# A ten-place ring for the expert weights, four neighbouring rows per partition for gate and up, and a rearranged router

## The chip, the cores and the metric

One core of a Trainium2 chip runs the whole layer. The metric is device time in microseconds (us): the median of several executions, and for the profile one execution whose instructions and transfers were recorded. Engines are TensorE (PE, matmuls; PEld its weight loads), VectorE (DVE), ScalarE (ACT), GpSimd (POOL) and SyncE (SP), which issues nearly all transfers. 16 DMA engines carry them.

## The reference

One layer: a mixer (gated DeltaNet and a convolution branch) and then a mixture of experts over 256 tokens of width 1024, all in float32. The part that matters here, shortened:

```
def moe_ffn(hn, w_router, b_router, w_gate_up, b_gate_up, w_down, b_down):
    logits = tokens @ w_router + b_router
    top_vals, top_idx = lax.top_k(logits, TOP_K)          # 4 of 32 experts
    gates = jax.nn.softmax(top_vals)
    ...
    def expert_block(args):
        xb, e = args
        gu = xb @ w_gate_up[e] + b_gate_up[e]             # 1024 x 2048
        gate = jnp.minimum(gu[:, :D_FF], SWIGLU_LIMIT)
        up = jnp.clip(gu[:, D_FF:], -SWIGLU_LIMIT, SWIGLU_LIMIT)
        act = (up + 1.0) * gate * jax.nn.sigmoid(SWIGLU_ALPHA * gate)
        return act @ w_down[e] + b_down[e]                # 1024 x 1024
    ...
reference: h = h + mixer(rms_norm(h)); h = h + moe_ffn(rms_norm(h)); out = rms_norm(h)[:, N_META:]
```

The kernel reads the weights of all 32 experts once, 12 MB each.

## The kernel before

The mixer comes first. Its weights pass in groups of 2 MB through two buffers (`mix_w`); its tensors lie in parts of `ring`, which later holds expert weights. The mixer ends in four output tiles (`out_tile(t, c)`: token half t, column half c, weights in groups 12 and 13), which VectorE adds to `acc` (`add_out`).

Then the router: squares and root of each token half, `normed` tokens `hN`, turned by TensorE (`turn_router`), scaled into `hn2T`, multiplied by `wr` (`logits`), and the top four by VectorE (`choose`). Position products (`tris`, `msk`) give each token its slot in its expert; `tab` holds slots and gates. `keep_warm` issues matmuls whose result nobody uses.

An expert is worked in a block of 64 tokens (`SLOTS`), 33 blocks in all: at place `WIDEPOS` of the order stands the expert with the most tokens, and it gets two blocks. A block on TensorE: `gate_up` (four quarters of 8 products with 512 columns, 64 instructions, each float32 product being two), the turning of its result (`turn_gu`, line 1039), the gather of the next block's tokens (by a one-hot matrix `oh`), and `down` (32 instructions, in two halves). The result is scattered back and added to `acc`.

The weights lie in `ring`, 20 MB: gate and up for two experts (8 MB each, four transfers), and down for one (4 MB, two transfers). Each transfer is 2 MB, 16 KB per partition. SP issues them in program order and waits, before each, until the matmuls that used the place have been done (`m_gu`, `m_y`). For an expert at place p it issues gate and up of p, then down of p - 1; from place 29 on, down first (`DOWN_FIRST`). `expert_of` reads the order, which VectorE works out (`s_ord`). For the two-block expert, `down` of the first block is put off until the second block's gate and up are through:

```
if n == WIDEPOS + 1:
    down(MAIN, n - 1, 16 * (p + 1), lambda: None)
...
def next_down(p, at):
    for q in range(FT // 4):
        sp.wait_ge(m_y, (FT // 4) * last_block(p - 1) + (q + 1))
        load_down(at, q)
```

## Time and profile before

| | |
|---|---|
| Median of 3 runs | 1280.29 us (1275.31 to 1281.44) |
| The profiled execution | 1281.44 us |
| Its span, first to last instruction | 1279.6 us |
| TensorE busy | 1218.0 us (95%), 5860 instructions |
| VectorE busy | 470.5 us (37%) |
| ScalarE busy | 163.7 us (13%) |
| Read from HBM | 434.35 MB, 340 GB/s over the span |

TensorE's matmuls overlap and their ends are modelled, so a busy share of 95% doesn't say that it is the limit. The page also cuts the span into 40 slices of 32 us each. The mixer takes about eight of them, the router one, the experts the rest.

### The profile page before, as it was taken

To read this page: it belongs to the slowest core of one execution; us is meant where nothing else is said; L and a number is where in the kernel's file an instruction comes from. 1 tells how busy PE (TensorE), PEld (TensorE's weight loads), DVE (VectorE), ACT (ScalarE), POOL (GpSimd) and SP (SyncE) were. 2 spreads that over 40 slices of the span, in tenths; PEclk is the share of its full clock that TensorE was granted. 3 is DMA by queue.
4 is the path that set the end of the run, shared out by engine and by line. 5 is a ranking of instruction groups with operands and counts; after the bars stand their busy time and mean duration, and the time that the engine had idled before them with its cause. 6 is when DMAs were issued, how large, how long until landed. Compare 5 with 4: busy or idle time off the path is not lost.

```text
span 1279.6 us, 14228 instructions
## 1 busy us (share of the span) xinstructions
PE 1218.0 (95%) x5860; PEld 580.6 (45%) x5860; DVE 470.5 (37%) x1004; ACT 163.7 (13%) x309; POOL 7.6 (1%) x27
## 2 busy tenths in 40 slices
PE   8999999999999999998999999999998999989996
PEld 6887888875533333333333333333333333333332
DVE  2685787251533322333222222332222223332223
ACT  2232100311201100110000001111000010110102
POOL 2000000000000000000000000000000000000000
PEclk8989989999999999999999999999999999999999
DMA  5323211195999999999998799999999999999993
GB/s 184 132 84 114 67 67 66 67 375 228 392 419 427 419 428 427 428 426 429 428 426 364 324 426 427 428 428 426 428 428 427 427 428 427 427 424 376 429 426 136
DMA packets 45059, 436.39 MB, mean 341 GB/s; under 512 B 6026, under 2 KB 6251, under 8 KB 20379
## 3 DMA queue, kind: packets, MB, share of 16 engines
q1 hardware_dynamic: 44850, 435.31, 81.9%
q8 instruction: 48, 0.79, 0.3%
q10 hardware_dynamic: 136, 0.10, 0.1%
q14 instruction: 25, 0.20, 0.0%
HBM read 434.35 MB, written 1.05 MB: 340 GB/s over the span
## 4 chain that ended last, share of the span: by engine, by line
PE 66%; DMA 28%; DVE 3%; ACT 1%; issue 1%; SPq 0%; DVEq 0%; ACTq 0%
PE psum L713 63%; DMA ring<-in_w_down 28%; PE psum L1039 1%; PE psum L1011 1%; DVE ring L1388 1%; PE psum L1017 1%; DMA acc<-in_x 0%; PE psum L734 0%; DVE ring L1249 0%; DVE acc L1554 0%; ACT ring L512 0%; DVE acc L1649 0%; DVE ring L1245 0%; PE psum L769 0%; DVE work L1535 0%
## 5 line engine op out<-in xcount | busy, mean ns | idle before, releaser
L713 PE MATMUL psum<-ring,work 128*64 128x512 f32 (+1 forms) x3192 | 701.8, 594 | 35.0 <-DMA ring<-in_w_down 32.5
L713 PEld LDWEIGHTS psum<-ring,work 128*64 128x64 f32 (+1 forms) x3192 | 234.2, 137 | 477.6 <-issue 463.5
L713 PE MATMUL psum<-ring 128*128 128x256 f32 (+7 forms) x1016 | 233.3, 387 | 3.6 <-DVE ring L1381 2.7
L1527 DVE COPY work<-psum 128x512 f32<-128x512 f32 x33 | 22.8, 692 | 497.9 <-PE psum L713 497.9
L713 PEld LDWEIGHTS psum<-ring 128*128 128x128 f32 (+1 forms) x1016 | 183.1, 196 | 47.9 <-issue 17.5
L713 PE MATMUL psum<-work 128*128 128x64 f32 (+4 forms) x928 | 186.7, 474 | 4.8 <-DVE work L1345 2.9
L713 PEld LDWEIGHTS psum<-work 128*128 128x128 f32 (+4 forms) x928 | 79.0, 169 | 68.5 <-issue 59.8
L1554 DVE TENSOR_TENSOR acc<-acc,psum 128x1024 f32<-128x1024 f32 x66 | 77.4, 1213 | 5.1 <-PE psum L713 5.1
L659 ACT ACTIVATE work<-psum 128x512 f32<-128x512 f32 x33 | 19.7, 598 | 364.5 <-PE psum L713 364.5
L1522 DVE TENSOR_TENSOR work<-psum,gain 128x512 f32<-128x512 f32 x34 | 23.5, 692 | 104.3 <-PE psum L1011 104.3
L679 ACT ACTIVATE work<-psum 128x512 f32<-128x512 f32 x33 | 19.7, 597 | 296.8 <-PE psum L713 296.8
L1535 DVE TENSOR_TENSOR work<-psum,tabE 128x512 f32<-128x512 f32 x62 | 39.9, 686 | 37.0 <-PE psum L1039 37.0
L1317 DVE SCALAR_TENSOR_TENSOR ring<-ring,dwc 128x256 f32<-128x256 f32 x120 | 50.1, 479 | 0.8
L1039 PEld LDWEIGHTS psum<-ident,work 128*128 128x128 f32 x264 | 28.3, 141 | 25.5 <-issue 24.3
L675 ACT ACTIVATE work<-work 128x512 f32<-128x512 f32 x33 | 20.8, 632 | 146.3 <-DVE work L1538 146.3
L1039 PE MATMUL psum<-ident,work 128*128 128x128 f32 x264 | 36.3, 280 | 0.2 <-DVE work L1527 0.2
L1011 PEld LDWEIGHTS psum<-ident,work 128*128 128x128 f32 x136 | 14.3, 141 | 29.2 <-issue 27.6
L671 ACT ACTIVATE work<-psum 128x512 f32<-128x512 f32 x34 | 20.3, 598 | 40.8 <-PE psum L713 40.6
L1011 PE MATMUL psum<-ident,work 128*128 128x128 f32 x136 | 22.3, 286 | 1.5 <-ACT work L671 1.5
L1543 DVE SCALAR_TENSOR_TENSOR work<-work 128x512 f32<-128x512 f32 x33 | 22.9, 693 | 1.1
L1547 DVE TENSOR_TENSOR work<-work 128x512 f32<-128x512 f32 x33 | 22.8, 691 | 1.1
L1517 DVE TENSOR_SCALAR work<-iota,tabE 128x128 f32<-128x128 f32 (+1 forms) x64 | 21.8, 341 | 0.0
(222 smaller groups left out, 417.6 us busy)
## 6 DMA issues: line engine op xcount, KB each, us to landing
ring<-in_w_gate_up SPq DMA_DIRECT2D x128, 2048.0 KB, 25.4
ring<-in_w_down SPq DMA_DIRECT2D x64, 2048.0 KB, 22.4
ring<-in_w_in SPq DMA_DIRECT2D x6, 2048.0 KB, 9.0
ring<-in_w_merge SPq DMA_DIRECT2D x4, 2048.0 KB, 8.0
ring<-in_w_out SPq DMA_DIRECT2D x2, 2048.0 KB, 10.7
ring<-in_w_conv_out SPq DMA_DIRECT2D x1, 2048.0 KB, 7.8
ring<-in_w_dn_out SPq DMA_DIRECT2D x1, 2048.0 KB, 8.3
acc<-in_x SPq DMA_DIRECT2D x1, 1024.0 KB, 5.6
```

The source lines that it names most:

```text
L675: nc.scalar.activation(sg[:, :, :], tS[:, :, 0, :], ACT.Sigmoid, scale=1.702).then_inc(S["sig"][0], 1)
L713: return nc.tensor.matmul(o, l, r, start=a, stop=z, **kw)
L1011: last = nc.tensor.transpose(pb[4][:, j * P:(j + 1) * P], xt[:, j * P:(j + 1) * P], ident[:, :])
L1039: last = nc.tensor.transpose(pb[2 + b][:, (f % 4) * P:(f % 4 + 1) * P], gu_s[:, f * P:(f + 1) * P], ident[:, :])
L1317: ins = V.scalar_tensor_tensor(out=ucT[:, c, :], in0=src, scalar=w, in1=ucT[:, c, :], op0=ALU.mult, op1=ALU.add)
L1517: V.tensor_scalar(og[:, t, :].rearrange("p (a s) -> p a s", a=2), row.unsqueeze(1).to_broadcast([P, 2, SLOTS]), slot, gate, ALU.is_equal, ...
L1522: V.tensor_tensor(dst.rearrange("p (c j) s -> p j c s", c=2), pb[4].rearrange("p (j c s) -> p j c s", c=2, s=SLOTS), gain.rearrange("p (c ...
L1527: V.tensor_copy(gu_s[:, 512:1024].rearrange("p (four c) -> p four c", c=P), pb[1].rearrange("p (c four) -> p four c", c=P)).then_inc(S["ev ...
L1535: V.tensor_tensor(tS[:, f, :, :], pb[2 + b].rearrange("p (f g s) -> p f g s", f=FT // 2, g=2), bias[:, f, :].unsqueeze(3).to_broadcast([P, ...
L1543: V.scalar_tensor_tensor(out=hid[:, :, :], in0=tS[:, :, 1, :], scalar=1.0, in1=tS[:, :, 0, :], op0=ALU.add, op1=ALU.mult).then_inc(S["a"][ ...
L1547: V.tensor_tensor(hid[:, :, :], hid[:, :, :], sg[:, :, :], ALU.mult).then_inc(S["hid"][0], 1)
L1554: V.tensor_tensor(a, a, psum[:, b:b + 2, :], ALU.add).then_inc(S["add"][0], 1)
```

## The change

The ring becomes ten places of 2 MB (`place`) that are used in the order of the loads: part i = 6 p + part of expert p goes to place i mod 10, parts 0 to 3 being gate and up, 4 and 5 down. Gate and up are read four neighbouring rows per partition. From the third expert on, one transfer loads two parts, 4 MB with 32 KB per partition, and signals once (`signals`, `landed`); for the first two experts each part is still its own transfer of 2 MB. A load waits until the part ten back (for a pair: the later of the two) has been used. Down follows its own expert's gate and up. `WIDEPOS` is 14, and `down` is no longer put off there. The loads ahead of the first block stand at other points of the mixer's end; `yT`, `hn2T` and `wr` move from `ring` to `work`.

The router turns the tokens before the root is known (the root scales the logits), between the output tiles, a half at a time; the top-four mask is one compare and one reduce; the gates are worked out behind the first gather; the first gather gives turned tokens at once. At the end the Sqrt table is loaded in the last block.

```diff
-WIDEPOS = 12
-DOWN_FIRST = E - 4
+WIDEPOS = 14
+PARTS = 6
+PLACES = 10
...
+        CHUNK = 4 * D
+        place = [ring[:, at * CHUNK:(at + 1) * CHUNK] for at in (0, 1, 2, 3, 8, 9, 4, 5, 6, 7)]
...
+        def chunk(p, part):
+
+            return PARTS * p + part
+
+        def signals(p, part):
+
+            return p < 2 or part >= 4 or part % 2 == 0
+
+        def landed(eng, p, part):
+
+            i = chunk(p, part)
+            if signals(p, part):
+                times = sum(signals(*divmod(j, PARTS)) for j in range(i % PLACES, i + 1, PLACES))
+                eng.wait_ge(s_part[i % PLACES], 16 * times)
...
+            def load(p, part, e):
+                i = chunk(p, part)
+                if part < 4 and p < 2:
+                    rows4 = w_gate_up[0][e].rearrange("(q p k) n -> q p k n", p=P, k=4)[part // 2]
+                    dst = place[i % PLACES].rearrange("p (k n) -> p k n", k=2)
+                    sp.dma_start(dst, rows4[:, 2 * (part % 2):2 * (part % 2) + 2, :]).then_inc(s_part[i % PLACES], 16)
+                    return
+                if part < 4:
+                    at = CHUNK * (0, 1, 2, 3, 8, 9, 4, 5, 6, 7)[i % PLACES]
+                    src = w_gate_up[0][e].rearrange("(q p k) n -> q p (k n)", p=P, k=4)[part // 2]
+                    sp.dma_start(ring[:, at:at + 2 * CHUNK], src).then_inc(s_part[i % PLACES], 16)
+                    return
+                src = w_down[0][e].rearrange("(q p k) n -> q p (k n)", p=P, k=4)[part - 4]
+                sp.dma_start(place[i % PLACES], src).then_inc(s_part[i % PLACES], 16)
...
-            for q in (0, 1):
-                load_gate_up(0, 0, q)
+            load(0, 0, 0)
+            load(0, 1, 0)
             sp.wait_ge(s_og, 2)
             sp.dma_start(mix_group(12)[1], mix_group(12)[0]).then_inc(s_mixw[0], 16)
+            load(1, 3, 1)
             sp.wait_ge(s_cb, KT)
             sp.dma_start(mix_group(13)[1], mix_group(13)[0]).then_inc(s_mixw[2], 16)
-            for q in (2, 3):
-                load_gate_up(0, 0, q)
+            load(0, 2, 0)
+            load(0, 3, 0)
+            sp.wait_ge(s_ab2, KT)
+            load(1, 2, 1)
+            load(0, 5, 0)
             sp.wait_ge(s_yv, KT)
-            load_gate_up(1, 1, 0)
-            sp.wait_ge(s_wo, 3)
-            load_gate_up(1, 1, 1)
+            load(1, 0, 1)
+            sp.wait_ge(s_wo, 2)
+            load(1, 1, 1)
             sp.wait_ge(s_wo, 4)
-            load_gate_up(1, 1, 2)
-            for q in range(FT // 4):
-                load_down(0, q)
-            sp.wait_ge(s_lg, NT)
-            load_gate_up(1, 1, 3)
-
-            def next_gate_up(p, at):
-                for q in range(KT // 2):
-                    sp.wait_ge(m_gu, (KT // 2) * last_block(p - 2) + (q + 1))
-                    load_gate_up(at, p % 2, q)
-
-            def next_down(p, at):
-                for q in range(FT // 4):
-                    sp.wait_ge(m_y, (FT // 4) * last_block(p - 1) + (q + 1))
-                    load_down(at, q)
-
+            load(0, 4, 0)
+
+            def next_load(p, part, e):
+                last = part if p < 2 or part >= 4 else part + 1
+                used, its_part = divmod(chunk(p, last) - PLACES, PARTS)
+                if its_part < 4:
+                    sp.wait_ge(m_gu, 4 * last_block(used) + its_part + 1)
+                else:
+                    sp.wait_ge(m_y, 2 * last_block(used) + its_part - 3)
+                load(p, part, e)
+
+            next_load(1, 4, 1)
+            next_load(1, 5, 1)
             sp.wait_ge(s_ord, 3)
-            before = 1
+
+            def all_parts(n):
+                e = expert_of(sp, n)
+                for part in (0, 2, 4, 5):
+                    next_load(position(n), part, e)
+
             for p in range(2, E):
-                at = expert_of(sp, last_block(p))
-                if p > DOWN_FIRST:
-                    next_down(p - 1, before)
-                next_gate_up(p, at)
-                if p <= DOWN_FIRST:
-                    next_down(p - 1, before)
-                before = at
+                all_parts(last_block(p))
...
+                if n >= NB - 1:
+                    nc.scalar.activation(st[:, 31:32], eps[:, 0:1], ACT.Sqrt)
...
-                nc.scalar.activation(st[:, 31:32], eps[:, 0:1], ACT.Sqrt)
...
+            def turn_router(t, ks):
+
+                pe.wait_ge(s_wov, NT * (ks[-1] // 4) + t + 1)
+                rows_ = acc[:, t, :].rearrange("p (q c four) -> p q four c", four=4, c=P)
+                for k in ks:
+                    last = nc.tensor.transpose(turned(t, k), rows_[:, k // 4, k % 4, :], ident[:, :])
                 last.then_inc(s_r5, 1)
...
             out_tile(0, 0)
-            out_tile(0, 1)
-            out_tile(1, 0)
-            turn_router(0)
-            out_tile(1, 1)
-            logits(0)
-            turn_router(1)
-            keep_warm(3, 2 * P, 5)
-            logits(1)
-            keep_warm(5, 2 * P, 5)
-
-            pe.wait_ge(s_msk, 4)
-            mm(pb[0][:, 0:E], tris[:, :], msk[:, 0, :])
-            mm(pb[0][:, E:2 * E], tris[:, :], msk[:, 1, :], True, False)
+            out_tile(1, 0, {2: lambda: turn_router(0, range(4))})
+            out_tile(0, 1, {2: lambda: turn_router(1, range(4))})
+            out_tile(1, 1, {2: lambda: turn_router(0, range(4, KT)), 5: first_logits})
+            logits(1, range(4))
+            keep_warm(1, P, 3)
+            turn_router(1, range(4, KT))
+            keep_warm(3, P, 5)
+            pe.wait_ge(s_hv, KT // 2 + 4)
+            pe.wait_ge(s_r6, 2)
+            logits(1, range(4, KT))
+            keep_warm(7, P, 5)
+
+            pe.wait_ge(s_msk, 2)
+            mm(pb[0][:, 0:E], tri[:, :], msk[:, 0, :])
+            mm(pb[0][:, E:2 * E], tri[:, :], msk[:, 1, :], True, False)
             mm(pb[0][:, E:2 * E], ones[:, :], msk[:, 0, :], False, True).then_inc(s_pos, 1)
             for t in range(NT):
                 last = mm(pb[3][0:E, 0:P], msk[:, t, :], ones[:, :], t == 0, t == NT - 1)
             last.then_inc(s_pos, 1)
-            keep_warm(5, 2 * P, 5)
+            keep_warm(2, P, 5)
...
+                    landed(pe, p, q)
+                    w2 = place[chunk(p, q) % PLACES].rearrange("p (k n) -> p k n", k=2)
...
-                if n == WIDEPOS:
-                    turn_gathered(MAIN, n + 1)
-                else:
-                    down(MAIN, n, 16 * (p + 1), lambda: turn_gathered(MAIN, n + 1))
+                down(MAIN, n, p, lambda: turn_gathered(MAIN, n + 1))
...
-            gather(MAIN, 0)
-            turn_gathered(MAIN, 0)
+            wait(pe, MAIN, "oh", 0, NT)
+            for k in range(KT):
+                for t in range(NT):
+                    last = mm(pb[4][:, k * SLOTS:(k + 1) * SLOTS], hN[:, t, k * P:(k + 1) * P], oh[:, t, :], t == 0, t == NT - 1)
+            last.then_inc(m_ga, 1)
...
-                for k in range(TOPK):
-                    idx = topf[:, t, k:k + 1]
-                    if k == 0:
-                        step(V.tensor_scalar(msk[:, t, :], iota[:, 0:E], idx, None, ALU.is_equal))
-                    else:
-                        settle()
-                        ins = V.scalar_tensor_tensor(out=msk[:, t, :], in0=iota[:, 0:E], scalar=idx, in1=msk[:, t, :],
-                                                     op0=ALU.is_equal, op1=ALU.add)
-                        if k < TOPK - 1:
-                            step(ins)
-                        else:
-                            ins.then_inc(s_msk, 1)
+                step(V.tensor_tensor(cmp, iota[:, 0:E].unsqueeze(1).to_broadcast([P, TOPK, E]),
+                                     topf[:, t, 0:TOPK].unsqueeze(2).to_broadcast([P, TOPK, E]), ALU.is_equal))
+                settle()
+                V.tensor_reduce(msk[:, t, :], cmp.rearrange("p k e -> p e k"), mybir.AxisListType.X, ALU.add).then_inc(s_msk, 1)
...
             add_out(0, 0)
+            v.wait_ge(s_wr, 32)
+            v.wait_ge(s_r5, 1)
+            scaled(0, 0, 4)
+            add_out(1, 0)
+            v.wait_ge(s_r5, 2)
+            scaled(1, 0, 4)
             add_out(0, 1)
+            roots(0)
+            v.wait_ge(s_r5, 3)
+            scaled(0, 4, 8)
             normed(0)
-            add_out(1, 0)
-            scaled(0)
-            add_out(1, 1)
-            normed(1)
             v.wait_ge(s_const, 7)
             choose(0)
-            scaled(1)
+            add_out(1, 1)
+            v.wait_ge(s_r5, 4)
+            scaled(1, 6, 8)
+            roots(1)
             choose(1)
...
+            V.tensor_tensor(xg, pb[4].rearrange("p (k s) -> p k s", k=KT), gain, ALU.mult).then_inc(m_xg, 1)
```

SP, from the first expert loads to the first expert whose place in the order is read. Names are destination, source, partitions and elements. Before:

```order
L374 DMA ring<-in_w_gate_up 128x4096 x2
L407 DMA ring<-in_w_out 128x8x512
L409 DMA ring<-in_w_out 128x8x512
L374 DMA ring<-in_w_gate_up 128x4096 x5
L379 DMA ring<-in_w_down 128x4096 x2
L374 DMA ring<-in_w_gate_up 128x4096
L286 TENSOR_LOAD order
```

The same stretch of SP in the changed kernel, with the first expert behind it:

```order
L399 DMA ring<-in_w_gate_up 128x4096 x2
L435 DMA ring<-in_w_out 128x8x512
L399 DMA ring<-in_w_gate_up 128x4096
L438 DMA ring<-in_w_out 128x8x512
L399 DMA ring<-in_w_gate_up 128x4096 x3
L407 DMA ring<-in_w_down 128x4096
L399 DMA ring<-in_w_gate_up 128x4096 x2
L407 DMA ring<-in_w_down 128x4096 x3
L305 TENSOR_LOAD order
```

Ten loads of 2 MB stand ahead of the first block in both; the last two down loads of the new order wait for block 0.

TensorE, from the last output tile to the first block. `psum<-ring 128x512` before, `psum<-ring,work 128x512` after, are output tiles, 128x32 the logits and positions, `psum<-early` the unused matmuls, `64x512` with `ring` the first `gate_up`. Before:

```order
L713 MATMUL psum<-ring 128x512 x8
L713 MATMUL psum<-ring 128x32 x8
L969 MATMUL psum<-ident,work 128x128 x8
L713 MATMUL psum<-early 128x256 x3
L713 MATMUL psum<-ring 128x32 x8
L713 MATMUL psum<-early 128x256 x5
L713 MATMUL psum<-msk,early 128x32 x3
L713 MATMUL psum<-early,msk 32x128 x2
L713 MATMUL psum<-early 128x256 x5
L713 MATMUL psum<-work 64x512 x4
L1011 MATMUL psum<-ident,work 128x128 x4
```

TensorE in the changed kernel, from within the last output tile to the first gather:

```order
L733 MATMUL psum<-work 128x32 x8
L733 MATMUL psum<-ring,work 128x512 x3
L733 MATMUL psum<-work 128x32 x4
L733 MATMUL psum<-early 128x128
L992 MATMUL psum<-ident,acc 128x128 x4
L733 MATMUL psum<-early 128x128 x3
L733 MATMUL psum<-work 128x32 x4
L733 MATMUL psum<-early 128x128 x7
L733 MATMUL psum<-msk,early 128x32 x3
L733 MATMUL psum<-early,msk 32x128 x2
L733 MATMUL psum<-early 128x128 x2
L733 MATMUL psum<-work 128x64 x16
```

The logits of the first half moved into the last tile, half of the second half's logits ahead of its second turn, the unused matmuls are fewer columns, and the gather is 16 products of 64 columns in place of four of 512 and four transposes.

## Rows read from the trace of the kernel before

**Rows 1.** The page's 40 slices: granted clock in tenths, DMA rate.

```profile
PEclk8989989999999999999999999999999999999999
GB/s 184 132 84 114 67 67 66 67 375 228 392 419 427 419 428 427 428 426 429 428 426 364 324 426 427 428 428 426 428 428 427 427 428 427 427 424 376 429 426 136
```

**Rows 2.** Chain of waits, 1010 to 1130: start us, us, what.

```profile
1071.54 25.49 DMA ring<-in_w_down
...
1100.90 25.48 DMA ring<-in_w_down
```

**Rows 3.** Stretches: length, busy by engine (instructions), last three clock, DMA share, GB/s.

```profile
10.00:14.00 4.00, 3.29 (x18) 2.31 (x17) 2.40 (x6) 0.66 (x2) 0.00 (x0) 1.00 1.05 387
...
300.00:310.00 10.00, 10.00 (x25) 4.50 (x24) 1.76 (x4) 1.02 (x3) 0.00 (x0) 1.00 0.02 7
...
690.00:720.00 30.00, 26.94 (x129) 10.79 (x128) 8.18 (x15) 2.59 (x5) 0.00 (x0) 1.00 0.87 359
720.00:740.00 20.00, 20.00 (x98) 7.31 (x98) 7.49 (x14) 2.10 (x4) 0.00 (x0) 1.00 0.67 258
...
1010.00:1120.00 110.00, 102.75 (x482) 35.79 (x478) 29.43 (x55) 10.31 (x20) 0.00 (x0) 1.00 1.01 427
1150.00:1165.00 15.00, 13.49 (x64) 4.90 (x66) 3.10 (x8) 0.60 (x1) 0.00 (x0) 1.00 0.81 308
...
1250.00:1255.00 5.00, 5.00 (x24) 1.53 (x21) 0.69 (x1) 0.60 (x1) 0.00 (x0) 1.00 0.96 403
1255.00:1260.00 5.00, 5.00 (x27) 2.03 (x27) 4.42 (x7) 1.50 (x3) 0.00 (x0) 1.00 0.11 46
```

**Rows 4.** TensorE's timeline, last blocks: start us, us, line, operation, count.

```profile
1227.89 1.10 PE L1039 MATMUL psum<-ident,work 128*128 128x128 f32 x8
...
1254.78 1.09 PE L1039 MATMUL psum<-ident,work 128*128 128x128 f32 x8
...
1263.29 3.65 PE L713 MATMUL psum<-ring,work 128*64 128x512 f32 x16
```

**Rows 5.** SP's timeline near the two-block expert: start us, us, issues.

```profile
700.91 10.63 SPq L374 DMA_DIRECT2D ring<-in_w_gate_up  x4
727.86 4.51 SPq L379 DMA_DIRECT2D ring<-in_w_down  x2
```

**Rows 6.** TensorE's timeline, router and first blocks.

```profile
310.29 1.04 PE L969 MATMUL psum<-ident,work 128*128 128x128 f32 x8
311.16 8.74 PE L713 MATMUL psum<-ring 128*128 128x512 f32 x32
...
323.95 1.94 PE L713 MATMUL psum<-ring 128*128 128x32 f32 x16 [0.33 <-DVE ring L1427]
...
328.11 0.85 PE L713 MATMUL psum<-msk,early 128*128 128x32 f32 x6
...
336.09 13.95 PE L713 MATMUL psum<-ring,work 128*64 128x512 f32 x64
...
366.13 13.95 PE L713 MATMUL psum<-ring,work 128*64 128x512 f32 x64
```

**Rows 7.** VectorE's timeline, the second token half's choice.

```profile
325.93 0.19 DVE L1433 TENSOR_TENSOR lg<-psum,brt 128x32 f32<-128x32 f32 x1 [2.13 <-PE psum L713]
...
327.23 0.83 DVE L1448 SCALAR_TENSOR_TENSOR msk<-iota,topf,msk 128x32 f32<-128x32 f32 x3
```

**Rows 8.** Groups of TensorE by shape: count, busy us, mean ns, idle before.

```profile
L713 PE MATMUL psum<-work 128*128 128x64 f32 x304 | 40.0, 292 | 1.9 <-DVE work L1345 1.9
```

**Rows 9.** DMA rate in 40 slices of 1.25 us, 695 to 745.

```profile
GB/s 406 328 184 79 0 184 210 393 433 419 433 419 433 433 433 433 433 419 446 419 446 315 26 0 0 0 0 223 341 433 426 393 328 341 419 446 419 406 433 419
```

**Rows 10.** The page's DMA issues: count, KB each, median us to landing.

```profile
ring<-in_w_gate_up SPq DMA_DIRECT2D x128, 2048.0 KB, 25.4
```

**Rows 11.** ScalarE in the timeline of the end.

```profile
1270.47 1.28 ACT L694 ACT_TABLE_LOAD   x1 [2.82 <-issue]
1271.87 1.04 ACT L697 ACTIVATE work<-acc 128x1024 f32<-128x1024 f32 x1
```

More of the change, by code:

```diff
@@ L963, in out_tile @@
                 last.then_inc(s_wo, 1)
-            def turn_router(t):
-                pe.wait_ge(s_r4, t + 1)
-                for k in range(KT):
-                    last = nc.tensor.transpose(turned(t, k), hN[:, t, k * P:(k + 1) * P], ident[:, :])
-                last.then_inc(s_r5, 1)
-            def logits(t):
-                pe.wait_ge(s_wr, 32)
-                pe.wait_ge(s_r6, 4 * (t + 1))
-                pe.wait_ge(s_hv, KT // 2 + t + 1)
-                for k in range(KT):
-                    last = mm(pb[2 + 2 * t][:, 0:E], hn2T[:, k, t * P:(t + 1) * P], wr[:, k, :], k == 0, k == KT - 1)
-                last.then_inc(s_lg, 1)
@@ new lines, in logits, with first_logits @@
+            def logits(t, ks):
+                for k in ks:
+                    last = mm(pb[2 + 2 * t][:, 0:E], hn2T[t, k // 4][:, k % 4, :], wr[:, k, :], k == 0, k == KT - 1)
+                if ks[-1] == KT - 1:
+                    last.then_inc(s_lg, 1)
+            def first_logits():
+                pe.wait_ge(s_wr, 32)
+                pe.wait_ge(s_hv, KT // 2 + 3)
+                logits(0, range(KT))
+            out_tile(0, 0)
+            out_tile(1, 0, {2: lambda: turn_router(0, range(4))})
@@ L1040, in turn_gu, with down @@
                     last.then_inc(S["t"][0], 1)
-            def down(S, n, arrived, between):
+            def down(S, n, p, between):
                 wait(pe, S, "hid", n)
@@ L1073, in expert @@
                 p = position(n)
[L1074 to L1076 removed]
+                gate_up(MAIN, n, p, xg)
                 if n > 0:
@@ L1486, in _, with one_hot @@
-            settle()
-            v.wait_ge(s_tab, 2)
+            normed(1)
+            v.wait_ge(s_pos, 1)
+            V.tensor_tensor(tab[:, :, 2 * FT:2 * FT + NT].rearrange("p e t -> p t e"), pb[0][:, 0:NT * E].rearrange("p (t e) -> p t e", t=NT),
+                            msk[:, :, :], ALU.mult).then_inc(s_msk, 1)
+            v.wait_ge(s_msk, 3)
+            v.wait_ge(s_tab, 2)
+            def one_hot(S, n, row):
+                for t in range(NT):
+                    V.tensor_scalar(oh[:, t, :], row, table(n)[:, 2 * FT + t:2 * FT + t + 1], None, ALU.is_equal).then_inc(S["oh"][0], 1)
@@ L1490, in _, with gated_one_hot @@
+            def gated_one_hot(S, n, row):
+                for t in range(NT):
+                    V.tensor_scalar(og[:, t, :].rearrange("p (a s) -> p a s", a=2), row.unsqueeze(1).to_broadcast([P, 2, SLOTS]),
+                                    table(n)[:, 2 * FT + t:2 * FT + t + 1], table(n)[:, 2 * FT + NT + t:2 * FT + NT + t + 1],
+                                    ALU.is_equal, ALU.mult).then_inc(S["oh"][0], 1)
             gain = gain2[:, :].unsqueeze(2).to_broadcast([P, KT, SLOTS])
```

194 lines of the change are left out of this document (87 added, 107 removed).

## The prediction

> **What bounds the kernel now.** I read the page's slices first. From slice 9 on the transfers run near 428 GB/s and TensorE is granted its full clock, the 2.4 GHz level; slices 9, 10, 22, 23, 37 and the last are lower [rows 1]. So two clocks run against each other: weights arriving, and blocks of matmuls using them. The chain of waits inside a late stretch gives the first: the wait for `in_w_down` begins at 1071.54 and again at 1100.90, so an expert takes 29.36 us there [rows 2]. That is six transfers of 2 MB, 4.893 us each, at 428.6 GB/s, with the DMA share at 1.01 [rows 3]. TensorE's timeline gives the second: the first transposes of two neighbouring blocks, `L1039`, start 26.89 us apart [rows 4]. There are 33 blocks, since one expert is given two, but only 32 loads: 33 x 26.89 = 887 us against 32 x 29.36 = 940 us. The transfers are the longer of the two, and every idle microsecond of the DMA after the ring is full counts until TensorE becomes late.
>
> Where the DMA idles is in the table of stretches. It moves 7 GB/s in 300 to 310, when all that may be loaded was loaded; 359 and 258 in 690 to 740; 308 in 1150 to 1165 [rows 3]. Against 428 the second is worth 4.8 + 7.9 = 12.7 us and the third 4.2 us. The queue's timeline shows the second's cause: it issues four gate/up transfers up to 711.5 and then only at 727.86 a down transfer [rows 5]. SP works in order, and there it waits until the second block of the two-block expert gives the one down buffer back; the gate/up behind it wait too. The weights are all in at about 1255.5 (403 GB/s up to 1255, 46 in the five us behind) [rows 3], the last matmul of the last down ends at 1263.29 + 3.65 = 1266.94 [rows 4], and the span ends at 1279.6.
>
> **The start.** Ten transfers, 20 MB, may land before the first block in either kernel; then a place must be given back. In the changed kernel they are asked for from 259 us on as before, the last (`load(0, 4, 0)`) after the last output tile, and all are in some 6 us later. So the DMA then stands idle until the first quarter of block 0 is used: prefetching earlier is worth nothing by itself, and what counts is when block 0 starts, S. Before, S = 336.09 [rows 6].
>
> The router moves S. The output tiles end at 318.0 now: 311.16 + 8.74, less the 16 logit products of 1.9 that stand in the same row [rows 6]. The change takes 8 transposes (1.04) from ahead of the last tile, puts 12 among the tiles (1.5) and the first 16 logit products (1.94, the row at 323.95), so the tiles end at 320.5. Behind them come: half the second tile's logits 1.0, filler 0.25, four transposes 0.65, the scaling shared by VectorE and ScalarE 0.6, the other logits 1.0; together 3.5. The choice took 327.23 + 0.83 - 325.93 = 2.13 [rows 7]; one compare and one reduce for four dependent steps leave about 1.6. Then the position products 0.85 [rows 6] and two short table and one-hot steps 0.8, with 0.4 of filler in front of the gather: 7.2 so far. The gather now makes 16 turned products, 32 passes of 64 columns; that shape takes 40.0 / 304 = 0.131 each [rows 8], 4.2 in all, and no copy and turn follow. Last come the counts, the turned gates and two ScalarE copies, 1.6, over which the 0.7 of `xg` lies. S = 320.5 + 13.0 = 333.5, only 2.6 earlier. If the small products did not overlap, at that row's 0.292 each, S would be 338.7; without the fillers it would be 332.
>
> **The stream from there.** The first refill flows 1.4 after the quarter's end: the issue stands at 727.86 [rows 5], and in slices of 1.25 us the first bytes after the gap are in the one from 728.75, half filled [rows 9]. A quarter of gate/up takes 3.5 (13.95 for four [rows 6]), so restart is S + 4.9. Left are 62 transfers of 2 MB and 60 of 4 MB. The price of a packet follows from two rows: with 2 KB packets (`in_w_in`) 387 GB/s [rows 3], that is 5.42 us for 2 MB, 64 packets per DMA engine; with 16 KB packets 4.893, 8 per engine. The difference, 0.527 over 56 packets, is 9.4 ns a packet. Eight fewer packets make a 4 MB transfer 9.786 - 0.075 = 9.71 us, 0.8% less; all 60 give 4.5 us. The bounds: nothing (9.79), or what two more such steps would give (9.6); upward no row reaches, since bigger packets were never slower here.
>
> The Trainium skill, "DMA: Bandwidth & Descriptors", section "Anatomy of one DMA", gives a fit of 2.0 us plus bytes / 436e3 for one transfer (its path is another issuer's). By it a pair of 2 MB made one would save 2.0 us, an estimate of 120 us over 60 pairs. The row does not bear this out as a cost per transfer: 4.893 us for 2 MB is under the 6.8 of the fit, as several are in flight (25.4 us from issue to landing, five of them [rows 10]).
>
> Stalls, with the ring full at S. A 4 MB load needs two places back and lands as one. Expert 2's first pair waits for block 0's four quarters, S + 14.0 + 1.4, when the DMA is free at S + 14.7: 0.7 lost. Its second pair waits for block 0's whole down, S + 26.2 + 1.4, DMA free at 25.1: 2.5 lost. Block 1 starts 30.0 behind block 0 (366.13 - 336.09 [rows 6]), so expert 3's second pair waits until 30.0 + 26.9 + 1.4 = 58.3 against 56.8: 1.5 lost. After that TensorE gains 29.2 - 26.9 = 2.3 on each expert and no place is late. Sum 4.7. The two final-norm rows add 1.2.
>
> The two-block expert, now at 14. Expert 3's gate/up is in at S + 58.3 + 9.7 = 68.0, its down 9.8 later, and eleven experts of 2 x 9.71 + 2 x 4.893 = 29.2 and the norm rows' 1.2 follow: expert 14's down lands at S + 400. Block 14 starts at S + 30.0 + 13 x 26.89 = 379.6 and wants that down at 402, so TensorE has just caught up. The ring is in order of use, so nothing waits behind a buffer that is held longer. The tightest load is expert 17's second pair: fourteen parts of 4.86 lie between, so the DMA comes to it at S + 468, and its places, expert 15's down, are back at S + 379.6 + 3 x 26.9 + 1.4 = S + 461.7. Six us to spare; the 12.7 are gone. TensorE then lags by about 25 and has caught up by expert 26.
>
> All weights in: S + 4.9 + 62 x 4.893 + 60 x 9.71 + 1.2 + 4.7 = S + 896.8 = 1230.3.
>
> **The end.** The last pair lands 9.8 before that. TensorE has its two quarters left (7.0), then the 13.1 from the end of gate/up to the end of down (26.89 less 13.95, plus 0.2 for the landing): the last matmul ends at 1230.3 - 9.8 + 20.2 = 1240.7. With 2 MB loads it would be 3.5 earlier; that is the price of landing as one. Behind it stood 1279.6 - 1266.94 = 12.7; the Sqrt table load (1270.47, 1.28 [rows 11]) moves under the last down, where ScalarE waits anyway, and the first Square can start 1.3 earlier: 11.4. Span 1252.1. The profiled execution was 1.84 longer than its span and 1.15 above the median of the runs, so the forecast is 1253 us, 2.1% less. Check against the gaps: 12.7 + 4.2 + 4.5 + 1.3 = 22.7, the remaining 4 or 5 from the start and the end of the stream.
>
> **Rivals.**
> 1. *Packets give nothing, or part of a gap stays.* 9.79 per pair is +4.5; half the old gap near the two-block expert +6: 1258 to 1268. For it: the six us to spare hang on S + 400 and 26.9, and nothing in the trace shows a 32 KB packet.
> 2. *TensorE becomes the bound*, if the pairs go much faster. Blocks alone end at S + 30.0 + 32 x 26.89 = 1224, and 1224 + 11.4 + 0.7 = 1236. Against it: the rate is flat at 427 in a full stretch and near it in all full slices [rows 1, 3]. The fixed cost that the Trainium skill gives (same page and section), were it real here, would end at this number.
> 3. *The order does not do what it says*: the ring still runs dry by 12 to 17 us (the two old gaps return), 1266 to 1276, within 0.5% at its end.
> 4. *Slower*: four neighbouring rows in one packet stream worse than two. Mechanism: all of the 60 pairs, from block 0 to the end, each x longer. It decides at 27 / 60 = 0.45 us a pair, 10.16 us, or 413 GB/s. The farthest row, the 387 GB/s of 2 KB packets, would give 10.84 and 1320. Against it: the only two sizes seen rise with size.
>
> **How the numbers follow.** Forecast 0.64 (1246 to 1261, from S 332 to 338.7 and 9.6 to 9.79 a pair), rival 1 0.17, rival 2 0.07, rival 3 0.07, rival 4 0.05. The range reaches to rival 2's foot and through rival 1: 1237 to 1270. A measurement of this kernel tells about 0.5% from no change, 6.4 us. Faster by more: 0.64 + 0.17 + 0.07 and half of rival 3, 0.91; within: the other half and a little of rival 4, 0.05; slower: 0.04.
>
> **What would show it.** In the profile after: no dip of the GB/s slices between about 355 us and the end; 4 MB loads with 32 KB packets at about 432 GB/s for those alone; first gate/up matmul near 333; waits for gate/up, not down, on TensorE in the last six experts and near expert 14; the last matmul some 10 us behind the last byte. The forecast is wrong if the slices after the two-block expert dip, if a full stretch shows under 425 GB/s, if a block takes over 27 us, or if S is later than 339.

## The result and the profile after

The changed kernel takes 1264.69 us (median of 4 runs, 1260.95 to 1269.56) against 1280.87 for the kernel before on the same chip: a ratio of 0.9897, 95% interval 0.9864 to 0.9929. The forecast was 1253. The gain is 1.0% where 2.1% was forecast. The sign is right, and the time lies inside the forecast range.

The profiled execution took 1264.52 us, its span 1262.8. Its slices and its DMA issues on the page (beside [rows 1, 10]; the last number of an issue is the median us to landing):

```profile
PEclk8989998999989999999999999999999999999999
...
GB/s 187 134 71 129 68 68 67 67 382 419 217 373 385 427 427 432 431 429 430 428 430 429 428 426 394 431 430 429 434 430 430 428 430 427 431 431 428 430 425 128
...
ring<-in_w_gate_up SPq DMA_DIRECT2D x60, 4096.0 KB, 31.4
ring<-in_w_down SPq DMA_DIRECT2D x64, 2048.0 KB, 29.6
ring<-in_w_gate_up SPq DMA_DIRECT2D x8, 2048.0 KB, 17.4
```

The two old gaps (364 and 324; 376) are gone and full slices stand near 430 rather than 428. What is left: a low stretch from slice 11 to 13, and 394 in slice 25, behind the two-block expert. The table of stretches resolves them (columns as in [rows 3]: the last three are granted clock, DMA share, GB/s):

```profile
325.00:330.00 5.00, 4.49 (x34) 3.48 (x34) 3.72 (x19) 0.64 (x2) 0.00 (x0) 0.91 0.01 3
330.00:335.00 5.00, 5.00 (x20) 1.50 (x18) 4.61 (x15) 0.00 (x0) 0.00 (x0) 0.75 0.00 0
335.00:340.00 5.00, 5.00 (x26) 1.72 (x24) 0.00 (x0) 0.00 (x0) 0.00 (x0) 1.00 0.93 331
...
360.00:365.00 5.00, 5.00 (x10) 1.11 (x11) 2.48 (x7) 0.60 (x1) 0.00 (x0) 0.50 1.00 423
...
345.00:405.00 60.00, 58.80 (x253) 19.84 (x253) 16.58 (x33) 5.39 (x10) 0.00 (x0) 0.94 0.93 373
750.00:790.00 40.00, 40.00 (x190) 13.80 (x186) 8.19 (x15) 3.89 (x7) 0.00 (x0) 1.00 0.96 397
850.00:1210.00 360.00, 352.02 (x1622) 122.39 (x1619) 102.58 (x189) 33.92 (x63) 0.00 (x0) 0.99 1.00 430
...
1235.00:1240.00 5.00, 5.00 (x26) 2.03 (x24) 1.44 (x3) 0.60 (x1) 0.00 (x0) 1.00 0.62 262
...
1238.00:1239.00 1.00, 1.00 (x8) 0.44 (x5) 0.31 (x1) 0.00 (x0) 0.00 (x0) 1.00 0.58 246
...
1240.00:1241.00 1.00, 1.00 (x6) 0.20 (x2) 0.97 (x3) 0.00 (x0) 0.00 (x0) 1.00 0.04 16
```

Against 430 the stretch 345 to 405 loses 60 x 57 / 430 = 8.0 us and 750 to 790 loses 3.1. At the full rate the bytes would end at about 1238.05 (262 / 430 of the last five us). This reckoned point is what "last byte" means below, in every run. In fact the end trails: the engines are only 0.58 busy in 1238 to 1239, and the last bytes come between 1240 and 1241. TensorE's timeline (start us, us, work; the bracket is the wait ahead of it):

```profile
323.67 3.68 PE L733 MATMUL psum<-work 128*128 128x64 f32 x32
...
329.00 15.65 PE L733 MATMUL psum<-ring,work 128*64 128x512 f32 x64 [0.51 <-ACT work L724]
...
641.99 8.78 PE L733 MATMUL psum<-ring,work 128*64 128x512 f32 x32 [1.98 <-DMA ring<-in_w_gate_up]
671.22 7.09 PE L733 MATMUL psum<-ring,work 128*64 128x512 f32 x32 [0.43 <-DMA ring<-in_w_gate_up]
...
769.03 3.65 PE L733 MATMUL psum<-ring,work 128*64 128x512 f32 x16
...
773.20 17.39 PE L733 MATMUL psum<-ring,work 128*64 128x512 f32 x80
...
1230.48 7.09 PE L733 MATMUL psum<-ring,work 128*64 128x512 f32 x32 [2.11 <-DMA ring<-in_w_gate_up]
...
1243.51 3.65 PE L733 MATMUL psum<-ring,work 128*64 128x512 f32 x16 [0.56 <-ACT work L684]
...
1247.68 3.65 PE L733 MATMUL psum<-ring,work 128*64 128x512 f32 x16
```

Block 0 starts at 329.00 and its gate/up takes 15.65 rather than 13.95 [rows 6], under a clock of 0.75. (0.50 is the 1.2 GHz level; a figure between 0.50 and 1.00 is a stretch that holds both levels.) TensorE first waits for weights in block 11 (641.99), and always for the second pair of gate/up. The last product ends at 1251.33, 13.3 us behind the last byte as reckoned, and some 10.5 behind the bytes that really came last.

The stall behind the two-block expert can be seen in single microseconds, with SP's issues of that time:

```profile
763.89 13.48 SPq L404 DMA_DIRECT2D ring<-in_w_gate_up  x2
```

```profile
776.00:777.00 1.00, 1.00 (x6) 0.29 (x4) 0.00 (x0) 0.04 (x1) 0.00 (x0) 1.00 0.39 164
777.00:778.00 1.00, 1.00 (x8) 0.31 (x6) 0.00 (x0) 0.56 (x1) 0.00 (x0) 1.00 0.00 0
778.00:779.00 1.00, 1.00 (x8) 0.41 (x6) 0.00 (x0) 0.00 (x0) 0.00 (x0) 1.00 1.87 524
779.00:780.00 1.00, 1.00 (x7) 0.29 (x4) 0.00 (x0) 0.00 (x0) 0.00 (x0) 1.00 0.30 131
```

The second of these two issues is expert 16's second pair, in the places of expert 14's down. The first half of that down ends at 769.03 + 3.65 = 772.68, the second half (the first 16 of the 80 instructions at 773.20) at 776.85. The pair needs both places and goes out at 777; a part of 2 MB could have gone 4.2 us earlier. These four us lose 2.1 of the 3.1; the rest is spread over the 40.

ScalarE at the end:

```profile
1241.69 1.28 ACT L705 ACT_TABLE_LOAD   x1
...
1243.09 0.37 ACT L684 ACTIVATE work<-psum 128x256 f32<-128x256 f32 x1
```

The table load now stands ahead of a copy (`L684`, `pt_copy`) that the last down waits for: the 0.56 above. And the chain of waits in the transfer-bound stretch, where two experts now lie between two pieces:

```profile
1018.99 36.19 DMA ring<-in_w_gate_up
...
1077.33 36.30 DMA ring<-in_w_gate_up
...
1135.80 36.23 DMA ring<-in_w_gate_up
...
1194.18 36.26 DMA ring<-in_w_gate_up
```

175.19 / 6 = 29.20 us an expert, against 29.36 [rows 2] and 29.2 forecast.

### The profile page after: what moved, and what is told of

It is laid out like the page before. It is cut to its first block, busy times and chain, and to the rows that moved or that the text cites. A ratio compares the mean times of both kernels' runs of the same rounds, so it can differ in the third digit from the quotient of the medians.

```text
span 1262.8 us, 14068 instructions
## 1 busy us (share of the span) xinstructions
PE 1223.1 (97%) x5880; PEld 576.5 (46%) x5880; DVE 470.6 (37%) x998; ACT 161.6 (13%) x302; POOL 7.6 (1%) x27
## 4 chain that ended last, share of the span: by engine, by line
PE 77%; DMA 18%; DVE 3%; ACT 1%; issue 1%; DVEq 0%; SPq 0%; ACTq 0%
PE psum L733 72%; DMA ring<-in_w_gate_up 17%; PE psum L1068 2%; PE psum L1039 1%; PE psum L1045 1%; DVE ring L1416 1%; DMA acc<-in_x 0%; PE psum L754 0%; DVE ring L1345 0%; DVE ring L1277 0%; ACT ring L532 0%; DVE acc L1683 0%; DVE ring L1273 0%; PE psum L789 0%; DVE work L1555 0%
## 5 line engine op out<-in xcount | busy, mean ns | idle before, releaser
L733 PE MATMUL psum<-ring,work 128*64 128x512 f32 (+2 forms) x3256 | 742.5, 601 | 17.2 <-DMA ring<-in_w_gate_up 15.1
L733 PEld LDWEIGHTS psum<-ring,work 128*64 128x64 f32 (+2 forms) x3256 | 244.8, 140 | 485.5 <-issue 455.2
L733 PE MATMUL psum<-ring 128*128 128x256 f32 (+5 forms) x920 | 198.9, 373 | 3.3 <-DVE ring L1409 2.7
L733 PE MATMUL psum<-work 64*128 64x512 f32 (+4 forms) x984 | 191.3, 459 | 4.6 <-DVE work L1373 2.9
L733 PEld LDWEIGHTS psum<-ring 128*128 128x128 f32 (+1 forms) x920 | 165.0, 194 | 31.4 <-DVE ring L1409 3.5
L733 PEld LDWEIGHTS psum<-work 64*128 64x128 f32 (+3 forms) x984 | 84.3, 168 | 68.8 <-issue 60.3
L1510 DVE TENSOR_SCALAR work<-iota,tabE 128x128 f32<-128x128 f32 (+1 forms) x64 | 19.1, 342 | 0.0
## 6 DMA issues: line engine op xcount, KB each, us to landing
ring<-in_w_gate_up SPq DMA_DIRECT2D x60, 4096.0 KB, 31.4
```

The source lines that it names most:

```text
L733: return nc.tensor.matmul(o, l, r, start=a, stop=z, **kw)
```

## The experiments

One measure is needed first. Executions differ by up to 7 us in the mixer, ahead of all that is changed (before_again, below), so profiles are compared from the first load of expert weights: the execution's time less the start of that issue, "load to end". The table gathers the runs; "early" and "two-block" are the us lost in 345 to 405 and in 750 to 790, from the GB/s of these stretches against 430 (427 without pairs).

```
run           median us  ratio (95%)              load at  load to end  early  two-block
before        1280.87    1                        259.19   1022.3       -      -
before_again  (1274.59)  -                        252.50   1022.1       -      -
after         1264.69    0.9897 (0.9864-0.9929)   255.04   1009.5       8.0    3.1
after_again   1263.99    0.9896 (0.9874-0.9919)   256.50   1006.0       6.3    3.0
fillers       1263.29    0.9909 (0.9876-0.9942)   252.21   1010.5       4.3    4.6
parts_2mb     1259.84    0.9870 (0.9849-0.9891)   252.36   1000.8       0.8    0
mixed         1257.74    0.9855 (0.9833-0.9878)   252.97   1001.2       1.3    3.1
early5        (1261.48)  -                        255.23   1006.3       4.2    3.1
best1         1255.98    0.9830 (0.9807-0.9854)   255.37   1002.1       4.3    0.4
best1_again   1255.44    0.9821 (0.9794-0.9848)   256.20    998.5       2.7    0.3
single_table  1258.33    0.9842 (0.9821-0.9864)   256.28   1001.8       2.2    0
best2         1251.60    0.9800 (0.9777-0.9823)   253.71    997.9       2.7    0
```

Times in brackets are single executions. The profiled executions of parts_2mb and mixed took 1253.12 and 1254.14 us, 6.7 and 3.6 under their medians, so the medians say how long these kernels take.

**The kernel before, once more** (before_again). Nothing altered.

> The kernel before once more, for a second profile. The theory that block 0 starts 3 to 7 us earlier in the profiles of the changed kernels because of the router and more: block 0 starts at 336 us again (within 1 us). The rival, that the time up to the router's start varies from run to run by the clock TensorE is granted in the mixer: the first load of expert weights, at 259.19 us in the first profile, moves by 2 us or more, and block 0 with it, the 76.9 us between them staying.

SP's first load of expert weights and TensorE's first gate/up of this run:

```profile
252.50 0.90 SPq L374 DMA_DIRECT2D ring<-in_w_gate_up  x2
```

```profile
329.40 13.95 PE L713 MATMUL psum<-ring,work 128*64 128x512 f32 x64
```

6.7 us earlier than in the first profile, and 329.40 - 252.50 = 76.90 as before (336.09 - 259.19). So the mixer varies. Measured from the load, block 0 of the changed kernel starts at 329.00 - 255.04 = 73.96: the new router is worth 2.94 us, forecast 2.6.

**The changed kernel, once more** (after_again).

> The changed kernel once more, nothing altered, timed for a narrower interval and profiled a second time. The theory: the fall of TensorE's granted clock at the first two blocks (0.75 in 330-335, 0.50 in 360-365) belongs to the kernel, so a second profile shows it again and the first gate/up takes 15 to 16.5 us rather than 13.95; nothing flows for about 7 us behind the start of block 0; time 1260 to 1267 us. The rival: the fall was a matter of that one execution; then the clock reads 1.00 there, the first gate/up takes 13.95 us and the time is some 8 us lower, near 1256 us. Apart from both: where block 0 starts, 329 us in the first profile against a forecast of 333.5, tells whether the 4 us that the mixer ran ahead come with the change or vary from run to run.

```profile
330.46 13.95 PE L733 MATMUL psum<-ring,work 128*64 128x512 f32 x64 [0.51 <-ACT work L724]
```

The clock was 1.00 in 325 to 360 and 0.66 in 360 to 365: half the fall. The execution is 3.5 us shorter from load to end than the first profile, half of that at the restart and half in the early stretch, but the median stays at 1264. So how far the clock falls is a matter of the execution, as the rival said; a whole fall costs some 3.5 us more than a half one. What it costs against none is worked out in the account below.

**Longer fillers in the router** (fillers).

```diff
-            keep_warm(1, P, 3)
+            keep_warm(3, 2 * P, 3)
...
-            keep_warm(3, P, 5)
+            keep_warm(5, 2 * P, 5)
...
-            keep_warm(7, P, 5)
+            keep_warm(5, 2 * P, 5)
```

> The router's three filler runs of TensorE made as long as in the kernel before (3, 5 and 5 products of 256 columns for 1, 3 and 7 of 128). At 0.26 us per 128 columns (7 of them took 1.81 us in the changed kernel) that is 15 x 0.26 = 3.9 us more of TensorE's time ahead of block 0, less what falls into waits. The theory that the clock costs the early stage its time: the granted clock stays at 1.00 through blocks 0 and 1, gate/up takes 13.95 us (against 15.65 and 16.43), the restart of the weights comes 4.9 us behind the start of block 0 rather than 7.15, the dips behind it lose 4.7 us rather than 7.8; with a start up to 3.9 us later the end comes out 1 to 5 us earlier, 1260 to 1264 us, and more if the fillers hide. The rival, that the larger pairs' late release makes the restart and the dips: clock 1.00, restart and dips as in the changed kernel, and the time 2 to 4 us longer, 1267 to 1269 us.

```profile
330.00:335.00 5.00, 5.00 (x26) 1.72 (x24) 4.02 (x14) 0.00 (x0) 0.00 (x0) 1.00 0.42 105
...
345.00:405.00 60.00, 59.01 (x267) 20.35 (x264) 19.07 (x36) 6.61 (x13) 0.00 (x0) 1.00 0.95 399
750.00:790.00 40.00, 40.00 (x190) 14.11 (x186) 10.10 (x18) 3.29 (x6) 0.00 (x0) 1.00 0.94 381
```

Block 0 starts 76.16 behind the load, 2.2 later. With the full clock the restart is 5.4 us behind it (105 / 430 of five us ahead of 335, block 0 at 328.37), and the early stretch loses 4.3, near the forecast's 4.7. So at full clock the forecast's early stalls were right; but that the fillers kept the clock isn't shown, since three other kernels without them (parts_2mb, mixed and wide9, below) show no fall either. The time is that of the changed kernel, as the start is later, the two-block expert costs 1.5 more, and a later clock fall, in the last gate/up (8.78 instead of 7.09), takes another 1.7.

**The pairs alone undone** (parts_2mb). Each gate/up part of 2 MB is its own transfer.

```diff
+        def single(p):
+            return True
...
-            return p < 2 or part >= 4 or part % 2 == 0
+            return single(p) or part >= 4 or part % 2 == 0
...
-                if part < 4 and p < 2:
+                if part < 4 and single(p):
...
-                last = part if p < 2 or part >= 4 else part + 1
+                last = part if single(p) or part >= 4 else part + 1
...
-                for part in (0, 2, 4, 5):
+                for part in range(PARTS) if single(position(n)) else (0, 2, 4, 5):
```

> The pairs alone are undone: every gate/up part of 2 MB is its own transfer, with 16 KB packets, in the same ten places and the same order. The theory of the forecast: 4.5 us are lost in the rate of the stream, 29.36 us per expert in place of 29.2; at the end the last part of gate/up is there earlier by half a pair and wins 3.5 us back; the waits for gate/up in the transfer-bound stretch shrink, and no clock of 0.83 is left behind them; together 1262 to 1267 us, the same within a per cent. The rival, that late release of whole pairs is what kept the gain small: restart and dips shrink as well (7.8 us lost become 4 or less), the two-block dip at 765-780 goes, and the time falls to 1255-1259 us.

```profile
345.00:405.00 60.00, 60.00 (x272) 20.96 (x270) 19.11 (x34) 5.39 (x10) 0.00 (x0) 1.00 1.00 421
750.00:790.00 40.00, 40.00 (x192) 14.41 (x190) 16.36 (x30) 4.20 (x8) 0.00 (x0) 1.00 1.01 428
850.00:1210.00 360.00, 348.38 (x1616) 120.79 (x1614) 106.41 (x195) 34.65 (x65) 0.00 (x0) 1.00 1.01 427
```

```profile
1222.26 3.65 PE L737 MATMUL psum<-ring,work 128*64 128x512 f32 x16 [1.24 <-DMA ring<-in_w_gate_up]
```

427 for 430 GB/s: the packets' price is there. But the early loss is 0.8 (4.3 in fillers, which has pairs and the same clock of 1.00), the two-block dip is gone, and the median lies at 1259.84, between the two expectations; the intervals of this kernel and of the changed one just overlap. From load to end it is 5 to 9 us ahead of the changed kernel, part of which is the clock, 1.00 here; in the median it is 4.2 us shorter. The last part is seen at 1222.26, some 6 us ahead of the last byte (1228.5), so single parts gain less at the end than the 3.5 expected: the last product comes 11.2 behind the last byte rather than 13.3 - 3.5 = 9.8.

**Single parts at both ends** (mixed). The same edit with

```diff
+            return p < 5 or p >= E - 2
```

> Single 2 MB parts for the first five and the last two experts, 4 MB pairs between them. The theory that pairs pay in the transfer-bound stretch and cost at both ends: the rate in 1020-1200 stays at 430 GB/s and 29.2 us per expert; the last part of gate/up is seen 4.9 us earlier, so that the last product comes 9.5 to 11 us behind the last byte rather than 13.3; the dips in 345-395 lose 5 us or less rather than 7.8; 4 to 7 us off the changed kernel, 1257 to 1261 us. The rival, that the clock alone makes the early dips: only the end gains, 3 us or less, 1261 to 1264 us.

```profile
345.00:405.00 60.00, 59.58 (x270) 20.98 (x272) 19.14 (x35) 5.66 (x11) 0.00 (x0) 1.00 1.00 421
750.00:790.00 40.00, 40.00 (x190) 14.21 (x188) 14.57 (x24) 4.79 (x9) 0.00 (x0) 1.00 0.96 397
```

In time as the first theory had it, with the early loss at 1.3. The end gained less than it said (the last product comes some 11 behind the last byte), and the loss at the two-block expert stays, at a clock of 1.00.

**Single parts in the first five alone** (early5: `return p < 5`).

> Single parts for the first five experts alone, pairs everywhere else, to part the early stalls from the end. The theory: the stretch 345-400 loses 2 us or less (7.5 with pairs), near 770 two to five us are lost as before, and the last product of the last down still ends 13 us behind the last byte; from the first load of expert weights to the end 1003 to 1006 us. The rival, that the early loss only moves (to the two-block expert or a later wait): over 1006.

```profile
345.00:405.00 60.00, 58.80 (x252) 19.84 (x250) 16.75 (x32) 5.46 (x11) 0.00 (x0) 0.94 0.95 400
```

```profile
1227.46 7.09 PE L737 MATMUL psum<-ring,work 128*64 128x512 f32 x32 [2.13 <-DMA ring<-in_w_gate_up]
```

Its number decides nothing: 1006.3 lies on the border, and 4.2 us are lost early, but this execution had the whole clock fall (0.73 in 330 to 335, 0.50 in 360 to 365). Beside the changed kernel's first profile, which had the same fall, it is 3.2 us shorter, and the end is as late as there.

**The two-block expert at another place** (wide17, wide9). `WIDEPOS = 17`, and `WIDEPOS = 9`, for 14.

> The changed kernel with the two-block expert at place 17 in place of 14. The forecast's reckoning, that spare time before that load grows by 2.3 us an expert as TensorE falls back: three places later no dip at all, nothing lost near 850. The rival, that TensorE had caught up three experts ahead of place 14 already, and that a second pair that lands as one holds each block's end by some 13 us behind its last byte: the stall stays what it was, 2 to 3 us, now near 850 to 860 us.

> The changed kernel with the two-block expert at place 9, two blocks ahead of where TensorE was first seen to wait (block 11). The theory of the catching up: TensorE still lags by 2 to 5 us there, so the stall near 640 is that much longer, 4 to 7 us, and TensorE's first wait for gate/up comes later by 11 or 12 experts. The forecast's reckoning with its six us to spare at 14, less 2.3 for each of five places: a stall of 5 to 7 us as well; this run alone doesn't tell the two apart, with wide17 beside it it gives the slope.

```profile
840.00:870.00 30.00, 30.00 (x142) 10.49 (x140) 8.19 (x15) 2.69 (x5) 0.00 (x0) 1.00 0.94 387
```

```profile
600.00:640.00 40.00, 40.00 (x188) 13.66 (x184) 8.88 (x16) 3.29 (x6) 0.00 (x0) 1.00 0.90 367
```

At 17 the loss is 30 x 43 / 430 = 3.0 us, at 9 it is 5.9. The spare time doesn't grow behind 14; TensorE had caught up. From load to end both take as long as the changed kernel's first profile (1009.8 and 1009.9).

**Pairs only where they cost nothing** (best1, best1_again). `single(p)` as below, and the table load moved behind the two copies:

```diff
+            return p < 5 or WIDEPOS <= p <= WIDEPOS + 2 or p >= E - 2
...
-                if n >= NB - 1:
-                    nc.scalar.activation(st[:, 31:32], eps[:, 0:1], ACT.Sqrt)
                 pt_copy(MAIN, n + 1, pT[:, (n + 1) % 2, :])
                 gathered_copy(MAIN, n + 1)
+                if n >= NB - 1:
+                    nc.scalar.activation(st[:, 31:32], eps[:, 0:1], ACT.Sqrt)
```

> Pairs only where they were seen to cost nothing: single 2 MB parts for the first five experts, for the two-block expert and the two behind it, and for the last two; and the Sqrt table load of the last blocks behind the two ScalarE copies that the last down waits for. The theory: a pair costs where TensorE stands at the ring's end (the first experts), where the two-block expert meets a TensorE that has caught up with the stream, and where the last pair lands as one; between them it is worth 0.16 us an expert. So no dip under 380 GB/s between 400 us and the end, the stretch around 740-780 that lost 4 to 5 us in the mixed kernel loses 1 or less, the last down starts 0.5 us earlier, and the time is 3 to 5 us under the mixed kernel, 1253 to 1256 us. The rival, that the dips at 740-780 come from the order of places and not from pairs: they stay, and the time stays near 1257 us.

> The kernel of best1 once more, beside the next two on one chip. If the fall of the granted clock at blocks 0 and 1 comes and goes between executions of one kernel, it may be absent here; then the first gate/up takes 13.95 us and the time from the first load of expert weights to the end is 998 to 1000 us rather than 1002. Median 1253 to 1257 us.

The first profile's ScalarE and TensorE at the last down, and the second profile's stretch:

```profile
1236.41 0.60 ACT L695 ACTIVATE work<-psum 128x512 f32<-128x512 f32 x1 [1.05 <-PE psum L737]
1237.03 1.28 ACT L711 ACT_TABLE_LOAD   x1
```

```profile
1236.31 3.65 PE L737 MATMUL psum<-ring,work 128*64 128x512 f32 x16
```

```profile
750.00:790.00 40.00, 40.00 (x191) 14.03 (x188) 12.88 (x23) 4.56 (x9) 0.00 (x0) 1.00 1.01 427
```

No wait ahead of the last down, no dip at the two-block expert, 1255.98 and 1255.44 us: 8 us under the changed kernel, with intervals apart from its own. The two profiles differ by 3.6 us, with and without the first part of the clock fall, as the changed kernel's two did.

**No pairs at all, with that table load** (single_table: `return True`).

> All gate/up as single 2 MB parts and the late table load of best1: beside best1 it tells what the pairs in the middle (experts 5 to 13 and 17 to 29) are worth. By the measured rates (430.0 GB/s in 850-1210 with pairs, 427.5 without) they are worth 0.17 us an expert, 22 x 0.17 = 3.7 us: 1257 to 1260 us against best1's 1254 to 1256. The rival, that the waits for whole pairs eat this too: the same time within 1 us.

From load to end 1001.8 against best1_again's 998.5, both with a clock of 0.66 in 360 to 365: 3.3 us for 22 experts, 0.15 us each, as the forecast priced the packets (8 packets of 9.4 ns in each of two pairs). In the medians (1258.33 and 1255.44) the intervals overlap.

**Fillers where TensorE waits anyway** (best2), added to best1: `keep_warm(2, P, 7)` ahead of block 0, `keep_warm(3, P, 7)` ahead of its down.

> best1 with five filler products of 128 columns on TensorE, where it waits anyway: two in the 0.51 us ahead of block 0, three in the 0.99 us ahead of its down (0.26 us each). The theory that the clock at blocks 0 and 1 falls for want of work just there: it stays at 1.00 in 325 to 370 and the median falls by 1 to 3 us, to 1252 to 1255 us. The rival, that it is decided in the router ahead of them: the fall comes as often as before, no difference over 0.1%.

```profile
355.00:360.00 5.00, 5.00 (x15) 1.48 (x15) 3.14 (x7) 0.60 (x1) 0.00 (x0) 0.84 1.00 423
360.00:365.00 5.00, 5.00 (x20) 1.49 (x18) 0.72 (x4) 0.00 (x0) 0.00 (x0) 0.82 0.75 256
```

The clock falls all the same, so it isn't for want of work just there. The median, 1251.60 us, is the best of all and 2.0% under the kernel before; that it is better than best1 isn't settled (intervals 0.9777 to 0.9823 and 0.9794 to 0.9848).

## Why the prediction was wrong, and what of it held

From load to end the forecast was 1252.1 + 1.84 - 259.19 = 994.75 us. The changed kernel's first profile has 14.7 more. The step that failed is the two-block expert, where the forecast had no loss left; the restart and the end were mis-sized, and a fall of the clock was not in it. The steps, one by one:

- *S, block 0*: right. 73.96 behind the load against 333.5 - 259.19 = 74.31, with a gather of 3.68 where 4.2 was reckoned. What the mixer does ahead of it varies by more than the router gained.
- *The price of a packet*: right. 29.20 us an expert, and 0.15 an expert between best1_again and single_table. For 44 transfers fewer (128 of 2 MB became 44 of 4 MB and 40 of 2 MB) that is 0.08 us each. The Trainium skill, "DMA: Bandwidth & Descriptors", section "Anatomy of one DMA", has a fixed 2.0 us per transfer on another issuer's path. The runs don't show it as a cost per transfer in this stream, where several are in flight (31.4 us from issue to landing). Rival 2, a much faster stream, fell.
- *Restart at S + 4.9*: mis-sized. 5.4 at full clock (3.5 for the quarter and 1.9, not 1.4, until bytes flow), S + 7.15 in the first profile (336.15).
- *Early stalls, 4.7 us*: right at full clock (4.3 in fillers), 8.0 and 6.3 where the clock fell at blocks 0 and 1. The pairs and the fall add up: with the whole fall 8.0 is lost with pairs and 4.2 or 4.3 with single parts (early5, best1), with half of it 6.3 against 2.7 and 2.2 (best1_again, single_table), with none 4.3 against 0.8 and 1.3 (parts_2mb, mixed). So, by one profile for each, the pairs cost 3 to 4 here at every state of the clock. A whole fall costs 3 to 4 as well, besides 1.7 at the restart: some 5 us that the forecast did not have.
- *"TensorE has just caught up ... Six us to spare; the 12.7 are gone"*: this step failed. Three us stayed. The six us were reckoned for expert 17's second pair; by the same numbers expert 16's, which stalled, had only S + 438.9 less 434.8, 4.1. And the step asked only when expert 14's down is wanted. Its second pair lands 9.8 ahead of that, at S + 390.2 by the forecast's own numbers, and is wanted two quarters into the block, at S + 386.6: TensorE must have caught up before. The trace has the first wait in block 11. Caught up, TensorE ends a block some 13 us behind its last byte, as at the kernel's end. With D for the last byte of expert 14's down, the second block then ends at D + 13.3 + 26.9, and 1.9 later the places can be filled: D + 42.1. The DMA comes to expert 16's second pair at D + 29.2 + 9.7 = D + 38.9: 3.2 us lost, measured 3.1. This working was made with the result in hand, and its closeness is in part luck, as the waits ahead of it go between 0.4 and 2.2 us by turns. The runs carry it: the loss stays 3.0 at place 17, where the forecast's reckoning has none, it is 5.9 at place 9 (two experts short of the catching up, 2 x 2.3 less the 2.0 already waited in block 11, so about 2.6 more), and with single parts for these three experts it is 0.4 or less.
- *Stream end S + 896.8*: failed by the sum of these. The last byte is at S + 909: 2.25 from the restart, 3.3 early, 3.1 at the two-block expert, and 3.6 spread over the stream (0.4% of 886), which no run takes apart.
- *Last matmul 10.4 behind the last byte*: mis-sized, 13.3. The last pair was seen at 1230.48, 7.6 ahead of the last byte instead of 9.8. Counted from the bytes that really came last, near 1241, both distances are about as forecast; what the sum left out is that the stream doesn't keep its full rate to the end. And "where ScalarE waits anyway" was wrong by one instruction: the table load is in front of a copy that the down needs, 0.56. The 11.4 behind the last matmul came as forecast.

The terms: -0.35 + 2.25 + 3.3 + 3.1 + 3.6 + 2.9 + 0.1 = 14.9 of 14.7. Some 5 of it is the clock fall, 3.1 the two-block expert; of the rest the 3.6 stays open, and most of the 2.9 is the trailing end. The pairs' whole account is another matter. The forecast priced their cost at the start and the end and booked their rate as gain: they gave some 4.5 us back in the stream and took 3 to 4 in the first experts, 3 at the two-block expert and 2 at the end. At like clock (0.66 in 360 to 365 in both) single_table is 4.2 us shorter from load to end than after_again, 0.5 of it by the table load, and parts_2mb is 4.2 us shorter in the median (the intervals just overlap). That the pairs cost at these places is shown by best1, which puts them aside there alone (and moves the table load, 0.56) and lies 8 us under the changed kernel. That they pay between them rests on the rate and on one pair of profiles; in the medians best1 is ahead of single_table, but the intervals overlap. Rival 1 ("part of a gap stays") is what happened, inside its 1258 to 1268, with half of its reason: the packets did pay.

## What to carry to other kernels

A larger transfer asks for all its places at once and is seen only when all of it has landed. So its cheaper rate is to be weighed wherever the ring is full, where the consumer stands directly behind the stream, and at the end; use the large size between these places and the small one there. To find when a consumer has caught up, test each part of its work against its own landing, the earliest part first, not the last.

## What was not expected of the hardware

The mixer's length changes from one execution to the next with the granted clock: the first load of expert weights was issued between 252.2 and 259.2 us, in two profiles of one and the same kernel at 259.19 and 252.50. In these two the clock of the first 20 us was 0.89 and 1.00, that of 20 to 250 us 0.94 and 0.97.

At blocks 0 and 1 the granted clock fell in eight of twelve profiles of the ring kernels, to 0.50 to 0.82 in the lowest five us, between 325 and 370, though TensorE had no wait over 1.00 there. The four without a fall are those whose first load was issued by 252.97; in the eight others it was issued between 253.47 and 256.50. Why, no run shows. Later falls stand behind waits of about 2 us for a pair, but not behind all: of the changed kernel's six such waits five are followed by 32 instructions that take 8.78, the last (1230.48) by 7.09.
